# Expert rows scaled in place on ScalarE and summed by accumulating transposes, one pair of rows behind the dot products

## The chip, the cores and the metric

One core of one Trainium2 chip runs the whole program. The metric is the device time of one execution in microseconds (us), lower is better. TensorE (PE) multiplies, VectorE (DVE) and ScalarE (ACT) work on tiles of 128 partitions, GpSimd (POOL) issues the gathers, SyncE (SP) issues the other loads and the stores.

## What is computed

The program is two network blocks on 512 tokens of width 1024. The change touches only the last part, a layer of product-key experts and the final norm:

```python
PEER_HEADS, PEER_KEYS, PEER_TOPK = 8, 128, 16

def peer(hn, w_q, sub_keys, u_emb, v_emb):
    ...
    s_top, i_top = lax.top_k(s, PEER_TOPK)
    ...
    best, pos = lax.top_k(cand.reshape(B, T, PEER_HEADS, n_cand), PEER_TOPK)
    experts = jnp.take_along_axis(cand_idx.reshape(B, T, PEER_HEADS, n_cand), pos, axis=-1)
    gates = jax.nn.softmax(best, axis=-1).astype(hn.dtype)
    ...
    def chunk(args):
        xc, ec, gc = args
        u = u_emb[ec]
        a = jax.nn.gelu(jnp.einsum('nd,nkd->nk', xc, u))
        return jnp.einsum('nk,nkd->nd', gc * a, v_emb[ec])
...
    h = h + peer(rmsnorm(h, peer_norm_g[l]), peer_w_q[l], peer_sub_keys[l], peer_u[l], peer_v[l])
    return rmsnorm(h, final_norm_g)
```

Each token has 8 heads of 16 experts. An expert is a row u (dotted with the token) and a row v (added to the token with the weight gate x gelu(dot)).

## The kernel before

The engines run instruction lists written out by hand and wait for each other on semaphores. The stage of the change is the last one, from about 1263 us on.

Tokens lie in 4 tiles of 128. An **item** n (32 of them) is one head of one tile; `ITEM_TILE` says which. Each item has 16 **rows**: row i gathers, for each of the 128 tokens of the tile, its expert's u and v together (2 x 1024 f32, 8 KB for each partition, 1 MB for a row). So there are 512 gathers. POOL issues them in order (L2465), each into one of the buffers `ROW[ROW_PLACE[i]]`. There are 7 buffers for rows 0 to 69 (used in turn, i mod 7), 9 for rows 70 to 204 and 14 from row 205 on, because the space of the others is still in use. The gather of a row waits until the row that last lay in its buffer has been summed (`row_used`).

Rows go in **batches** b of two (the last four alone); q is the batch's number in its item, 0 to 7. What each engine does in batch b:

- DVE: `dots(b)` (L2305), one instruction for a row; in batches of odd q a piece of the selection of the experts of item n+2 (`best_keys` at q = 1 and 3, `best_pairs` at 5, `experts` at 7); `weigh(b)` (L2314), gate times gelu.
- ACT: `activate(b)` (L1626), the gelu; `diagonals(b)` (L1635), for each row a diagonal matrix, the identity scaled with the row's 128 weights.
- PE: `weighted_rows(b)` (L1232), for each row two matmuls of the diagonal with the two halves of v, accumulated in PSUM over the 128 rows of a tile; the trace has each of them as two records. Between batches PE does query matmuls for later items, and in the first 80 batches the memory attention and its output projection for the tokens of tiles 2 and 3 (`second_half`).

The residual of each tile lies token by token in `HTT`, put there by transposes on PE (`token_major`, L1187) and copies on ACT. When a tile's sum is full, `add_y` on DVE adds it to `HTT`; the final norm follows, and SP stores the tile. For the last tile this stands at the program's end as a chain of small steps.

In between, SP loads blocks of 2 MB of query weights (L552).

Of the kernel before, what the change touches and what calls it, by code (L numbers as in the profile page):

```python
# [67 lines left out]
ROW_KB = [48, 56, 64, 72, 80, 16 * FREE_SLOT, 16 * FREE_SLOT + 8, 40, 160, 176, 184, 32, 96, 112]  # L68
# [59 lines left out]
def build(nc, a, out):  # L128
# [8 lines left out]
    with ctx:  # L137
# [37 lines left out]
        def sm(n):  # L175
# [108 lines left out]
        HTT_A, HTT_B = area(120, 2, D), area(16 * QUERY_SLOT, 2, D)  # L284
        HNT_A, HNT_B = area(144, 2, D), area(16 * QUERY_SLOT + 8, 2, D)
        HTT = [HTT_A[:, 0, :], HTT_A[:, 1, :], HTT_B[:, 0, :], HTT_B[:, 1, :]]
# [18 lines left out]
        LAST_G = HNT[2]  # L305

# [5 lines left out]
        DIAG = [area(93 + i / 2, P) for i in range(4)]  # L312
# [56 lines left out]
            gelu_done wgt_ready diag_ready y_full y_free fin_sq fin_sqrt fin_ready  # L369
# [143 lines left out]
        j_tx = [[J.take(k) for k in (0, 3, 5, 7)]]  # L513
# [13 lines left out]
        j_tx.append([J.take(k) for k in (5, 6, 5, 6)])  # L527
        j_th.append([J.take(k) for k in (7, 5, 6, 7)])

# [8 lines left out]
        @block.sync  # L538
        def _(sp):
            sp.dma_start(vec[:, :], a["vec"]).then_inc(S["small_loaded"], 16)  # L540
            sp.dma_start(rows[:, :], a["rows"]).then_inc(S["small_loaded"], 16)
            sp.dma_start(ident[:, :], a["ident"]).then_inc(S["small_loaded"], 16)

            def load(b, slot):
                sp.dma_start(slots[slot].rearrange("p a k m -> p (a k m)"), a["weights"][b, :, :])\
                  .then_inc(w_full[slot], 16)

            def load_queries(m):
                if m:
                    sp.wait_ge(S["pq_used"], m)  # L550
                assert HEAD_OF[2 * [n for n in range(8) if load_of(n) == m][-1]] // 2 == QUERY_LOADS[m]
                sp.dma_start(PQW[:, :, :, :].rearrange("p a k m -> p (a k m)"), a["weights"][N_RING + QUERY_LOADS[m], :, :])\  # L552
                  .then_inc(S["pq_full"], 16)

            for b in range(N_RING):
                if b == 4:
                    sp.dma_start(X[:, :, :].rearrange("p a b -> p (a b)"), a["xin"]).then_inc(S["inputs_loaded"], 16)
                if b == N_RING - 1:
                    load_queries(0)
                if b >= 4:  # L560
                    sp.wait_ge(S["w_used"], max([c for c in range(b) if BLOCK_SLOT[c] == BLOCK_SLOT[b]], default=first_block["out2"] + 1) + 1)
                load(b, BLOCK_SLOT[b])

            for m in range(1, 5):
                load_queries(m)
            sp.wait_ge(S["y_free"], 2)
# [7 lines left out]
            sp.dma_start(out[3 * P:4 * P, :], HTT[3][:, :]).then_inc(S["out_stored"], 16)  # L574
            sp.wait_ge(S["out_stored"], 64)
# [3 lines left out]
        def _(pe):  # L579
# [639 lines left out]
            def weighted_rows(b):  # L1219

                for i in BATCHES[b]:
# [7 lines left out]
                    pe.wait_ge(row_full[ROW_PLACE[i]], 16 * ROW_USE[i])  # L1229
                    pe.wait_ge(S["diag_ready"], i + 1)  # L1230
                    for q in range(2):
                        ins = mm(bank(j_y[t][q]), DIAG[i % 4], ROW[ROW_PLACE[i]][:, D + 512 * q:D + 512 * q + 512],  # L1232
                                 start=first, stop=last)
                        if last:
                            done(ins, j_y[t][q])
                    if last:
                        pe.wait_ge(bank_full[j_y[t][1][0]], j_y[t][1][1])
                        pe.sem_inc(S["row_used"], 1)
                    else:
                        ins.then_inc(S["row_used"], 1)  # L1240

            def second_half(b):
# [13 lines left out]
                if e + 5 <= b < e + 9:  # L1256
                    t, q = divmod(b - e - 5, 2)
                    token_major(j_tx[1][b - e - 5], XB, 4 * q, t)
# [32 lines left out]
            token_major(j_tx[0][0], X, 0, 0)  # L1291
            first_scores(1)
            for m in range(1, 4):
                token_major(j_tx[0][m], X, 4 * (m % 2), m // 2)
# [6 lines left out]
            for n in range(ITEMS):  # L1301
                for q, b in enumerate(ITEM_BATCHES[n]):
                    weighted_rows(b)
                    if n % 2 == 0 and n // 2 + 2 < HEADS2:
# [3 lines left out]
                    second_half(b)  # L1308


        @block.scalar
        def _(act):
# [290 lines left out]
            for k in range(KC):  # L1603
                read_out(act, [j_mo[0][k]])
                fn(SQA[:, k, :], X[:, k, 0:HL], ACT.Square).then_inc(S["squared"], 1)
# [22 lines left out]
            def diagonals(b):  # L1628

                act.wait_ge(S["wgt_ready"], b + 1)  # L1630
                for i in BATCHES[b]:
                    if i >= 4:
                        act.wait_ge(S["row_used"], i - 3)
                    n, e = divmod(i, 16)
                    fn(DIAG[i % 4], ident[:, :], ACT.Copy, scale=GATES[:, n, e:e + 1]).then_inc(S["diag_ready"], 1)  # L1635

            def square(t):

                act.wait_ge(S["y_free"], t + 1)
                fn(JUNK[:, :], HTT[t][:, :], ACT.Square, accum_out=fsq[:, t:t + 1]).then_inc(S["fin_sq"], 1)  # L1640
# [6 lines left out]
            def second_half(b):  # L1647
# [18 lines left out]
                if e + 8 <= b < e + 12:  # L1666
                    t, q = divmod(b - e - 8, 2)
                    copy_out(j_tx[1][b - e - 8], HTT[2 + t][:, 512 * q:512 * q + 512])
# [11 lines left out]
            copy_out(j_tx[0][0], HTT[0][:, 0:512])  # L1680
            copy_out(j_sc0[1], S4[:, 1, :], 256)
            for m in range(1, 4):
                copy_out(j_tx[0][m], HTT[m // 2][:, 512 * (m % 2):512 * (m % 2) + 512])
# [9 lines left out]
            for n in range(ITEMS):  # L1693
                for q, b in enumerate(ITEM_BATCHES[n]):
# [7 lines left out]
                    diagonals(b)  # L1702
# [8 lines left out]
                    second_half(b)  # L1711
            fn(spare_col[:, :], eps_col[:, :], ACT.Abs_reciprocal_sqrt)
            for q in range(2):
                act.wait_ge(S["last_sum"], q + 1)
                fn(JUNK[:, 512 * q:512 * q + 512], HTT[3][:, 512 * q:512 * q + 512], ACT.Square, accum_out=last_sq[:, q:q + 1])\
# [9 lines left out]
            fn(HTT[3][:, 512:D], LAST_G[:, 512:D], ACT.Copy, scale=frt[:, 3:4]).then_inc(S["fin_ready"], 1)  # L1725
# [3 lines left out]
        def _(dve):  # L1729
# [463 lines left out]
            for c in range(8):  # L2193
                j = j_mo[0][c]
                full(dve, j)
                freed(v.tensor_tensor(X[:, c, 0:HL], bank(j, HL), X[:, c, 0:HL], ALU.add), j)
# [3 lines left out]
            rms_apply(RSA[:, :], "peer_g", X, HA, HL)  # L2200
# [115 lines left out]
            def add_y(t):  # L2316

                for q in range(2):
                    full(dve, j_y[t][q])
                freed(v.tensor_tensor(HTT[t][:, 0:512], HTT[t][:, 0:512], bank(j_y[t][0]), ALU.add), j_y[t][0])  # L2320
                freed(v.tensor_tensor(HTT[t][:, 512:D], HTT[t][:, 512:D], bank(j_y[t][1]), ALU.add), j_y[t][1])
                read_out(dve, j_y[t])
                dve.sem_inc(S["y_free"], 1)

            def finish(k, first, last):

                r = slice(first, last)
                dve.wait_ge(S["fin_sqrt"], k + 1)
                link(v.reciprocal(frt[:, r], frt[:, r]))
                link(v.tensor_scalar(fsq[:, r], fsq[:, r], 1.0 / D, EPS, ALU.mult, ALU.add))  # L2330
                link(newton(frt[:, r], fsq[:, r], ftmp[:, r]))
                for t in range(first, last):
                    v.scalar_tensor_tensor(out=HTT[t][:, :], in0=HTT[t][:, :], scalar=frt[:, t:t + 1], in1=FING[:, :],
                                           op0=ALU.mult, op1=ALU.mult).then_inc(S["fin_ready"], 1)
# [3 lines left out]
            read_out(dve, j_th[0] + j_tx[0])  # L2338
            for n in range(ITEMS):
                for q, b in enumerate(ITEM_BATCHES[n]):  # L2340
                    if (n, q) == (16, 0):
                        read_out(dve, j_th[1] + j_tx[1])
# [15 lines left out]
                    second_half(b)  # L2358
            for q in range(2):
                half = slice(512 * q, 512 * q + 512)  # L2360
                full(dve, j_y[3][q])
                v.tensor_tensor(HTT[3][:, half], HTT[3][:, half], bank(j_y[3][q]), ALU.add).then_inc(S["last_sum"], 1)
            for q in range(2):
                half = slice(512 * q, 512 * q + 512)
                dve.wait_ge(S["last_sum"], q + 1)
                v.tensor_tensor(LAST_G[:, half], HTT[3][:, half], FING[:, half], ALU.mult).then_inc(S["last_gain"], 1)
# [6 lines left out]
            v.tensor_scalar(HTT[3][:, 0:512], LAST_G[:, 0:512], frt[:, 3:4], None, ALU.mult).then_inc(S["fin_ready"], 1)  # L2373
# [3 lines left out]
        def _(pool):  # L2377
# [67 lines left out]
            read_out(pool, j_tx[0])  # L2445
            for i in range(N_ROWS):
# [5 lines left out]
                else:  # L2452
# [3 lines left out]
                    elif kb == 80 or kb < 32:  # L2456
                        pool.wait_ge(S["w_used"], N_RING - 2)
                    elif kb in (176, 184):
                        pool.wait_ge(S["mem_o_used"], 2)
                    elif kb in (32, 112):  # L2460
                        pool.wait_ge(S["h_ready"], 56)
                        read_out(pool, j_tx[1])
# [146 lines left out]
```

## Time and profile before

| | |
|---|---|
| median of 3 runs | 2612.52 us (2611.61 to 2614.7) |
| span of the profiled execution, first to last instruction | 2610.4 us |
| median less that span | 2.1 us |
| busy share of the span: PE, DVE, ACT, POOL | 89%, 55%, 26%, 23% |
| chain that ended last: PE, DMA, DVE | 55%, 32%, 8% |
| DMA bandwidth, mean over the span | 251 GB/s |

The profiled execution has no time of its own beside its span; the 2.1 us stand for what lies around it. Busy shares are means over stages with different limits. The chain that ended last is followed back from the last instruction, at each step to what released it.

### The profile page before, as it was taken

Reading aid. Unit: us, or ns where it says so; the run is one execution under the profiler, and the core shown is the slowest. Engines: PE = TensorE matmul, PEld = TensorE weight load, DVE = VectorE, ACT = ScalarE, POOL = GpSimd, SP = SyncE. Lnnn points to the kernel's source line nnn. Section 1 sums busy time; section 2 is a strip of 40 time slices with the busy share of each in tenths; the row PEclk is TensorE's granted clock in tenths of the full one; section 3 lists DMA queues with packets and bytes.
Section 4 is the critical chain, followed back from the end, with each engine's and each line's share of the span. In section 5 each row is a group of like instructions: output and inputs, shape, how many; then the busy total and the mean of one; then the engine's idle time right before and its main releaser. Section 6 shows DMA issues by size and latency. Waiting matters only on the chain.

```text
span 2610.4 us, 23382 instructions
## 1 busy us (share of the span) xinstructions
PE 2315.4 (89%) x7780; PEld 1235.5 (47%) x7780; DVE 1432.9 (55%) x3734; ACT 682.3 (26%) x1633; POOL 606.6 (23%) x566
## 2 busy tenths in 40 slices
PE   7999999999999989899988998898878878788886
PEld 3456554456554465458644444444334333343332
DVE  0010332055540966421776777787777677677775
ACT  2010013126320145412343222233222232222222
POOL 0002000010000000000244434445434444344441
PEclk8999999999999989999999999999999999999989
DMA  8101423100112100140699999999999999999996
GB/s 339 65 33 65 194 101 125 37 28 1 40 65 97 69 33 33 36 175 33 251 406 393 415 421 422 421 411 421 421 421 421 422 421 421 423 421 421 422 421 274
DMA packets 83798, 655.09 MB, mean 251 GB/s; under 512 B 9394, under 2 KB 9682, under 8 KB 11362
## 3 DMA queue, kind: packets, MB, share of 16 engines
q0 software_dynamic: 75760, 549.07, 50.9%
q1 hardware_dynamic: 7922, 104.55, 10.3%
q8 instruction: 64, 1.05, 0.2%
q14 instruction: 52, 0.43, 0.0%
HBM read 651.48 MB, written 2.10 MB: 250 GB/s over the span
## 4 chain that ended last, share of the span: by engine, by line
PE 55%; DMA 32%; DVE 8%; issue 2%; ACT 2%; POOL 0%; SPq 0%; DVEq 0%; POOLq 0%; ACTq 0%; PEldq 0%
DMA arena<-in_peer_uv,newton 30%; PE psum L596 21%; PE psum L1232 10%; PE psum L682 3%; PE psum L1108 2%; DVE arena L2305 2%; DMA arena<-in_weights 2%; PE psum L1173 1%; PE psum L836 1%; PE psum L890 1%; PE psum L1044 1%; DVE arena L2283 1%; PE psum L1201 1%; DVE small L2284 1%; PE psum L844 1%
## 5 line engine op out<-in xcount | busy, mean ns | idle before, releaser
L1232 PE MATMUL psum<-arena 128*128 128x512 f32 x2048 | 966.6, 620 | 212.3 <-ACT arena L1635 209.6
L2305 DVE CUSTOM_DVE_ANT_0 arena<-arena 128x1024 f32<-128x1024 f32 x512 | 620.8, 1224 | 283.6 <-DMA arena<-in_peer_uv,newton 279.9
L2465 POOL DMA_INDIRECT arena<-in_peer_uv,newton x512 | 564.3, 1102 | 834.7 <-PE psum L1232 709.9
L1232 PEld LDWEIGHTS psum<-arena 128*128 128x128 f32 x2048 | 394.0, 198 | 696.4 <-issue 691.8
L596 PE MATMUL psum<-arena 128*128 128x512 f32 (+2 forms) x1440 | 551.2, 544 | 10.6 <-ACT arena L1385 5.2
L596 PEld LDWEIGHTS psum<-arena 128*128 128x128 f32 (+1 forms) x1440 | 271.1, 189 | 287.8 <-issue 276.6
L1317 ACT ACTIVATE arena<-psum 128x512 f32<-128x512 f32 (+10 forms) x316 | 167.3, 546 | 661.4 <-PE psum L596 306.9
L1635 ACT ACTIVATE arena<-ident,newton 128x128 f32<-128x128 f32 x512 | 177.8, 394 | 266.6 <-DVE newton L2314 264.5
L1626 ACT ACTIVATE arena<-arena 128x2 f32<-128x2 f32 (+1 forms) x258 | 52.5, 203 | 659.3 <-DVE arena L2305 659.2
L1201 PE MATMUL psum<-arena 128*128 128x256 f32 x480 | 122.3, 380 | 1.9 <-DMA arena<-in_weights 1.5
L1201 PEld LDWEIGHTS psum<-arena 128*128 128x128 f32 x480 | 91.0, 190 | 63.2 <-issue 54.4
L682 PE MATMUL psum<-arena 128*128 128x512 f32 x192 | 85.2, 606 | 2.6 <-DMA arena<-in_weights 2.3
L2052 DVE SCALAR_TENSOR_TENSOR arena<-arena,vec 128x512 f32<-128x512 f32 x120 | 80.9, 749 | 0.0
L2381 POOL DMA_DIRECT2D arena<-in_sub_keys x1 | 0.5, 534 | 320.7 <-PE psum L1108 320.7
L2314 DVE TENSOR_TENSOR newton<-newton,arena 128x2 f32<-128x2 f32 (+1 forms) x258 | 42.0, 163 | 49.2 <-ACT arena L1626 44.9
L682 PEld LDWEIGHTS psum<-arena 128*128 128x128 f32 x192 | 37.2, 195 | 49.9 <-issue 46.9
L1173 PE MATMUL psum<-arena 128*128 128x256 f32 x256 | 60.4, 379 | 0.3 <-PE psum L1173 0.3
L1883 DVE TENSOR_SCALAR newton<-psum 128x512 f32<-128x512 f32 (+1 forms) x11 | 6.5, 594 | 96.4 <-PE psum L663 88.5
L1108 PE MATMUL psum<-arena 128*128 128x256 f32 x256 | 57.0, 379 | 0.9 <-ACT arena L1317 0.9
L1173 PEld LDWEIGHTS psum<-arena 128*128 128x128 f32 x256 | 48.3, 190 | 18.2 <-issue 13.1
L1108 PEld LDWEIGHTS psum<-arena 128*128 128x128 f32 x256 | 48.4, 190 | 8.2 <-issue 1.7
L2402 POOL TENSOR_TENSOR arena<-arena 128x768 f32<-128x768 f32 x4 | 7.2, 1804 | 193.3 <-ACT arena L1317 193.3
(318 smaller groups left out, 2034.2 us busy)
## 6 DMA issues: line engine op xcount, KB each, us to landing
arena<-in_weights SPq DMA_DIRECT2D x47, 2048.0 KB, 8.6
arena<-in_peer_uv,newton POOLq DMA_INDIRECT x512, 24.9
arena<-in_xin SPq DMA_DIRECT2D x1, 3072.0 KB, 27.8
arena<-in_fnet_w POOLq DMA_DIRECT2D x1, 2048.0 KB, 20.1
arena<-in_cmp_w POOLq DMA_DIRECT2D x1, 2048.0 KB, 7.5
out<-arena SPq DMA_DIRECT2D x4, 512.0 KB, 11.8
arena<-in_pool_band POOLq DMA_DIRECT2D x1, 1280.0 KB, 9.7
arena<-in_dft_l POOLq DMA_DIRECT2D x1, 1028.0 KB, 12.1
```

The source lines that it names most:

```text
L596: ins = mm(bank(j, n, p1=m), w[:, k, 0:m], src[:, k, lo:lo + n], start=(k == 0), stop=(k == kc - 1))
L682: ins = mm(bank(j), H[:, k, t * P:(t + 1) * P], w[:, :, k, :], start=(k == 0), stop=(k == KC - 1))
L1108: ins = mm(bank(j, HL), w[:, c % 4, k, :], HM[:, s, k, :], start=(k == 0), stop=(k == KC - 1))
L1173: ins = mm(bank(j, HL), w[:, c % 4, k, :], MO[:, s, k, :], start=(k == 0), stop=(k == KC - 1))
L1201: ins = mm(bank(j, HL, HL * p), PQW[:, 2 * (hp % 2) + p, k, :], (HA, HB)[s][:, k, :], start=(k == 0), stop=(k == KC - 1))
L1232: ins = mm(bank(j_y[t][q]), DIAG[i % 4], ROW[ROW_PLACE[i]][:, D + 512 * q:D + 512 * q + 512], start=first, stop=last)
L1317: ins = fn(dst, bank(j, n, lo, p0, p1), func)
L1626: fn(x, x, ACT.Gelu_apprx_tanh).then_inc(S["gelu_done"], 1)
L1635: fn(DIAG[i % 4], ident[:, :], ACT.Copy, scale=GATES[:, n, e:e + 1]).then_inc(S["diag_ready"], 1)
L2052: ins = v.scalar_tensor_tensor(out=CACC[:, c, :], in0=src, scalar=w, in1=CACC[:, c, :], op0=ALU.mult, op1=ALU.add)
L2305: v.tensor_tensor_reduce(out=u, in0=u, in1=HNT[ITEM_TILE[i // 16]][:, :], scale=1.0, scalar=0.0, op0=ALU.mult, op1=ALU.add, accum_out=DOTS ...
L2465: g.indirect_dma_start(out=ROW[ROW_PLACE[i]][:, :], out_offset=None, in_=a["peer_uv"], in_offset=bass.IndirectOffsetOnAxis(ap=IDX[:, n, e: ...
```

## The change

The weight now goes onto the row itself. ACT multiplies the v half of the row's buffer in place (`scale_rows`, 128x1024 for a row), and PE adds the row to PSUM by eight accumulating 128x128 transposes against the identity, so the sum stands feature by feature. The residual is left feature by feature too (`XA` for tiles 0 and 1, `XB` for 2 and 3). When a tile is full, its sum is copied to SBUF, and residual and sum are transposed together into a PSUM bank (`turn_x`, `turn_y`). `HTT`, its transposes (`j_tx`) and the diagonals go. `weigh` and `scale_rows` of batch b-1 stand in batch b, behind `dots(b)` and the piece of selection there. The 14th buffer lies elsewhere. The stores of tiles 0 to 2 read 512-byte pieces.

```diff
-    HTT_A, HTT_B = area(120, 2, D), area(16 * QUERY_SLOT, 2, D)
+    XA = area(120, KC, HL)
+    TOKEN = [(XA, XA, XB, XB)[t][:, :, t % 2 * P:(t % 2 + 1) * P] for t in range(4)]
...
# SyncE
-                sp.dma_start(out[t * P:(t + 1) * P, :], HTT[t][:, :]).then_inc(S["out_stored"], 16)
+                sp.dma_start(out[t * P:(t + 1) * P, :].rearrange("t (k d) -> t k d", k=KC), TOKEN[t]).then_inc(S["out_stored"], 16)
...
# TensorE
-                    pe.wait_ge(row_full[ROW_PLACE[i]], 16 * ROW_USE[i])
-                    pe.wait_ge(S["diag_ready"], i + 1)
+                    pe.wait_ge(S["row_scaled"], i + 1)
                     for q in range(2):
-                        ins = mm(bank(j_y[t][q]), DIAG[i % 4], ROW[ROW_PLACE[i]][:, D + 512 * q:D + 512 * q + 512],
-                                 start=first, stop=last)
+                        for m in range(4):
+                            lo = D + (4 * q + m) * P
+                            ins = mm(bank(j_y[t][q], P, m * P), ROW[ROW_PLACE[i]][:, lo:lo + P], ident[:, :],
+                                     start=(first and m == 0), stop=last, is_transpose=True, skip_group_check=True)
...
+            def turn_y(t):
+
+                for q in range(2):
+                    if t == 3 and q == 0:
+                        pe.wait_ge(S["last_sum"], 1)
+                    else:
+                        pe.wait_ge(S["y_out"], 2 * t + q + (t < 3))
+                    for m in range(4):
+                        ins = mm(bank(j_turn[t][q], P, m * P), TOKEN[t][:, 4 * q + m, :], ident[:, :],
+                                 start=False, stop=True, is_transpose=True, skip_group_check=True)
+                    done(ins, j_turn[t][q])
...
# ScalarE
-            def diagonals(b):
+            def scale_rows(b):
 
                 act.wait_ge(S["wgt_ready"], b + 1)
                 for i in BATCHES[b]:
-                    if i >= 4:
-                        act.wait_ge(S["row_used"], i - 3)
                     n, e = divmod(i, 16)
-                    fn(DIAG[i % 4], ident[:, :], ACT.Copy, scale=GATES[:, n, e:e + 1]).then_inc(S["diag_ready"], 1)
+                    v_row = ROW[ROW_PLACE[i]][:, D:2 * D]
+                    fn(v_row, v_row, ACT.Copy, scale=GATES[:, n, e:e + 1]).then_inc(S["row_scaled"], 1)
...
-                    diagonals(b)
+                    if b:
+                        scale_rows(b - 1)
...
# VectorE
                     dots(b)
                     if n + 2 < ITEMS and q in (1, 3):
                         best_keys(n + 2, q // 2)
...
-                    weigh(b)
-                    if q == 1 and n - 1 in TILE_LAST:
-                        add_y(ITEM_TILE[n - 1])
+                    if b:
+                        weigh(b - 1)
...
+            weigh(len(BATCHES) - 1)
+            full(dve, j_y[3][0])
+            dve.wait_ge(S["x_turned"], 7)
+            v.tensor_copy(TOKEN[3][:, 0:4, :], bank(j_y[3][0]).rearrange("p (a b) -> p a b", b=P)).then_inc(S["last_sum"], 1)
```

DVE at the end of item 0's batch 1 and in its batch 2 (q = 1 and 2) before: the selection piece of q = 1 (MAX to MAX_INDEX), then the weights (L2314) of the batch dotted just ahead of it, then two dot products (L2305, each with a row that reads its sum) and their weights.

```order
L2249 MAX small<-arena 128x8
L2250 MAX_INDEX small<-small,arena 128x8
L2314 TENSOR_TENSOR newton<-newton,arena 128x2
L2305 ISA arena<-arena 128x1024
L2305 ISA arena 128x1
L2305 ISA arena<-arena 128x1024
L2305 ISA arena 128x1
L2314 TENSOR_TENSOR newton<-newton,arena 128x2
```

DVE from the program's first dot products on after the change (L2348 are the dots, L2357 the weights):

```order
L2348 ISA arena<-arena 128x1024
L2348 ISA arena 128x1
L2348 ISA arena<-arena 128x1024
L2348 ISA arena 128x1
L2348 ISA arena<-arena 128x1024
L2348 ISA arena 128x1
L2348 ISA arena<-arena 128x1024
L2348 ISA arena 128x1
L2306 COPY arena<-arena 128x256
...
L2293 MAX_INDEX small<-small,arena 128x8
L2357 TENSOR_TENSOR newton<-newton,arena 128x2
```

Four dots and a whole piece of selection now stand ahead of the first weights, which are those of rows 0 and 1; before, they stood behind the first two dots.

ACT at the same place before (L1626 gelu, L1635 the diagonals of a batch):

```order
L1626 ACT_TABLE_LOAD
L1626 ACTIVATE arena<-arena 128x2
L1635 ACTIVATE arena<-ident,newton 128x128 x2
L1626 ACTIVATE arena<-arena 128x2
L1635 ACTIVATE arena<-ident,newton 128x128 x2
```

And after the change (L1646 gelu, L1654 the scaling of two rows):

```order
L1646 ACT_TABLE_LOAD
L1646 ACTIVATE arena<-arena 128x2 x2
L1654 ACTIVATE arena<-arena,newton 128x1024 x2
L1646 ACTIVATE arena<-arena 128x2
L1654 ACTIVATE arena<-arena,newton 128x1024 x2
```

Two gelus stand ahead of the first scaling, and a scaling is eight times as wide as a diagonal.

## Rows read from the trace of the kernel before

**Rows 1.** Windows of the three buffer stages: us, busy by engine, clock, DMA share, GB/s

```profile
1290.00:1453.00 163.00, 145.43 (x424) 78.03 (x423) 119.96 (x330) 55.87 (x140) 67.76 (x61) 0.97 1.00 401
1453.00:1793.00 340.00, 298.70 (x841) 153.50 (x840) 258.47 (x704) 96.59 (x259) 148.37 (x136) 0.98 1.01 419
1793.00:2585.00 792.00, 642.25 (x1541) 294.82 (x1540) 572.78 (x1527) 207.45 (x560) 339.35 (x307) 0.95 1.01 421
```

**Rows 2.** Gathers issued, median us to landing: first, row 21, then the three stages

```profile
arena<-in_peer_uv,newton POOLq DMA_INDIRECT x1, 5.6
...
arena<-in_peer_uv,newton POOLq DMA_INDIRECT x1, 6.9
...
arena<-in_peer_uv,newton POOLq DMA_INDIRECT x61, 8.9
...
arena<-in_peer_uv,newton POOLq DMA_INDIRECT x136, 13.7
...
arena<-in_peer_uv,newton POOLq DMA_INDIRECT x307, 26.6
```

**Rows 3.** Chain that ended last, from row 23's dot to row 31's gather

```profile
1335.23 1.25 DVE arena L2305 x2
...
1339.51 3.67 PE psum L1232 x8
...
1346.90 8.37 DMA arena<-in_peer_uv,newton
```

**Rows 4.** Timeline of DVE: selection pieces of q = 1 and 7, rows 7 and 67

```profile
1282.13 0.29 DVE L2263 COPY arena<-arena 128x256 f32<-128x256 f32 x1
...
1284.16 0.16 DVE L2314 TENSOR_TENSOR newton<-newton,arena 128x2 f32<-128x2 f32 x1
...
1292.59 1.23 DVE L2305 CUSTOM_DVE_ANT_0 arena<-arena 128x1024 f32<-128x1024 f32 x1 [1.26 <-DMA arena<-in_peer_uv,newton]
...
1313.01 1.23 DVE L2305 CUSTOM_DVE_ANT_0 arena<-arena 128x1024 f32<-128x1024 f32 x1 [1.81 <-DMA arena<-in_peer_uv,newton]
...
1314.16 0.42 DVE L2282 TENSOR_TENSOR arena<-small,vec 128x256 f32<-128x256 f32 x1
...
1317.65 0.16 DVE L2314 TENSOR_TENSOR newton<-newton,arena 128x2 f32<-128x2 f32 x1
...
1455.70 1.23 DVE L2305 CUSTOM_DVE_ANT_0 arena<-arena 128x1024 f32<-128x1024 f32 x1 [1.26 <-DMA arena<-in_peer_uv,newton]
```

**Rows 5.** ACT groups from 1262 us on, by form: busy, mean ns

```profile
L1640 ACT ACTIVATE arena<-arena 128x1024 f32<-128x1024 f32 x3 | 3.1, 1047 | 0.0
...
L1725 ACT ACTIVATE arena<-arena,small 128x512 f32<-128x512 f32 x1 | 0.7, 723 | 0.9 <-DVEq L2371 0.9
```

**Rows 6.** Timeline: transposes on PE, a batch's matmuls, then POOL; diagonals on ACT

```profile
1254.71 3.22 PE L1187 MATMUL psum<-ident,arena 128*128 128x128 f32 x28
...
1280.51 5.37 PE L1232 MATMUL psum<-arena 128*128 128x512 f32 x8 [2.92 <-ACT arena L1635]
...
1284.36 0.69 ACT L1635 ACTIVATE arena<-ident,newton 128x128 f32<-128x128 f32 x2 [1.91 <-DVE newton L2314]
...
1286.15 0.94 POOL L2465 DMA_INDIRECT arena<-in_peer_uv,newton  x1 [1.56 <-PE psum L1232]
```

**Rows 7.** Windows: PE busy and granted clock in ten sparse microseconds

```profile
1420.00:1430.00 10.00, 3.88 (x14) 2.24 (x14) 6.50 (x18) 0.90 (x3) 1.89 (x2) 0.74 1.01 426
```

**Rows 8.** End of the chain that ended last

```profile
2569.91 29.65 DMA arena<-in_peer_uv,newton
...
2601.69 0.14 issue
...
2602.96 0.70 DVE arena L2362
...
2603.68 0.73 ACT arena L1715 x2
...
2606.68 0.72 ACT arena L1725
```

More of the change, by code:

```diff
@@ L526, in build @@
         j_rms_pe.append(J.take(7))
-        j_tx.append([J.take(k) for k in (5, 6, 5, 6)])
         j_th.append([J.take(k) for k in (7, 5, 6, 7)])
+        j_turn = [[J.take(5), J.take(6)] for _ in range(4)]
         first_block, at = {}, 0
@@ L1303, in _ @@
                     weighted_rows(b)
+                    if n in TILE_LAST and q == 4:
+                        turn_x(ITEM_TILE[n])
+                    if n - 1 in TILE_LAST and q == 1:
+                        turn_y(ITEM_TILE[n - 1])
                     if n % 2 == 0 and n // 2 + 2 < HEADS2:
@@ L1604, in _ @@
                 read_out(act, [j_mo[0][k]])
-                fn(SQA[:, k, :], X[:, k, 0:HL], ACT.Square).then_inc(S["squared"], 1)
+                fn(SQA[:, k, :], XA[:, k, :], ACT.Square).then_inc(S["squared"], 1)
             root(j_rms_pe[0], RSA[:, :], HL)
@@ L1701, in _ @@
                         topk_exp(n + 2)
-                    diagonals(b)
+                    if b:
+                        scale_rows(b - 1)
+                    if n - 1 in TILE_LAST and q == 1:
+                        y_out(ITEM_TILE[n - 1])
+                    if n - 1 in TILE_LAST and q == 2:
+                        token_out(ITEM_TILE[n - 1])
                     if n % 2 == 1 and n // 2 + 2 < HEADS2:
@@ L1711, in _ @@
                     second_half(b)
+            scale_rows(len(BATCHES) - 1)
             fn(spare_col[:, :], eps_col[:, :], ACT.Abs_reciprocal_sqrt)
+            y_out(3, 1)
             for q in range(2):
-                act.wait_ge(S["last_sum"], q + 1)
-                fn(JUNK[:, 512 * q:512 * q + 512], HTT[3][:, 512 * q:512 * q + 512], ACT.Square, accum_out=last_sq[:, q:q + 1])\
+                full(act, j_turn[3][q])
+                fn(JUNK[:, 512 * q:512 * q + 512], bank(j_turn[3][q]), ACT.Square, accum_out=last_sq[:, q:q + 1])\
                     .then_inc(S["last_sq"], 1)
@@ L2314, in weigh @@
                 v.tensor_tensor(gate, gate, DOTS[:, i:i + k], ALU.mult).then_inc(S["wgt_ready"], 1)
[L2316 to L2323, printed above, removed]
             def finish(k, first, last):
@@ L2328, in finish @@
                 dve.wait_ge(S["fin_sqrt"], k + 1)
+                dve.wait_ge(S["tok_ready"], last)
                 link(v.reciprocal(frt[:, r], frt[:, r]))
@@ L2358, in _ @@
                     second_half(b)
+            weigh(len(BATCHES) - 1)
+            full(dve, j_y[3][0])
+            dve.wait_ge(S["x_turned"], 7)
+            v.tensor_copy(TOKEN[3][:, 0:4, :], bank(j_y[3][0]).rearrange("p (a b) -> p a b", b=P)).then_inc(S["last_sum"], 1)
             for q in range(2):
                 half = slice(512 * q, 512 * q + 512)
[L2361 to L2366, printed above, removed]
+                full(dve, j_turn[3][q])
+                dve.wait_ge(S["last_sq"], q + 1)
+                v.tensor_tensor(LAST_G[:, half], bank(j_turn[3][q]), FING[:, half], ALU.mult).then_inc(S["last_gain"], 1)
             dve.wait_ge(S["last_root"], 2)
```

78 lines of the change are left out of this document (44 added, 34 removed).

## The prediction

> **What bounds the kernel now.** I read the windows of the gather stage first. From 1453 us on, the DMA engines are busy all the time (share 1.01) at 419 to 421 GB/s, while PE, DVE and ACT all have idle time [rows 1]. A gather is 1.049 MB, so at 421 GB/s a row costs 2.49 us, whatever the engines do. There a change on the engines can neither gain nor lose, as long as the buffers come back in time. From 1290 to 1453 us, the stretch with 7 buffers, the rate is 401 GB/s: over 163 us that is 163 x (1 - 401/421) = 7.7 us less than full speed.
>
> The second view is the time from the issue of a gather to its landing [rows 2]. The very first gather, with nothing ahead of it, takes 5.6 us. In the three stretches the medians are 8.9, 13.7 and 26.6 us. What exceeds 5.6 us is queueing, and that is the kernel's reserve: by so much a gather could be issued later and still land on time. The reserve is 3.3 us with 7 buffers, 8.1 with 9, 21 with 14.
>
> The third view is the chain that ended last. In the 7-buffer stretch it runs dot, selection, PE, then the gather that waited for the buffer (8.37 us), and then the next dot [rows 3]. So there the loop over the buffers is already close to setting the pace, and this is where the change has to be judged.
>
> **The change part by part.**
>
> *The buffers are held longer.* Before, the weights of batch b came behind its own dots. Now they come behind the dots of batch b+1 and the selection piece there. Take the quads of rows 4k to 4k+3: batch q even has rows 4k and 4k+1, batch q odd has 4k+2 and 4k+3. Row 4k is now weighed after the dot of row 4k+3 and a selection piece. Its buffer takes, with 7 buffers, the gather of row 4k+7. Row 4k+7 is the last row of the next quad. So the program now holds a loop that advances four rows for each turn, from the landing of 4k+3 to the landing of 4k+7:
>
> - from the start of a dot to the next DVE instruction 1.15 us (1313.01 to 1314.16) [rows 4]
> - the selection piece 2.03 us at q = 1 (1282.13 to 1284.16) and 3.49 at q = 7 (1314.16 to 1317.65) [rows 4]; the two others lie between, so I take the middle, 2.76
> - from the weights' start on DVE to ACT's start 0.20 (1284.16 to 1284.36) [rows 4, 6]
> - scaling 128x1024 on ACT, which the trace does not show. Below stands a square of the same width, 1.05 us; above, twice the scaled copy of 512 columns, 1.45 [rows 5]. One instruction pays its start once, so I take 1.14
> - from ACT to PE 0.14 [rows 8]
> - eight transposes: 28 of them took 3.22 us [rows 6]; with some 0.28 for the last to drain, one is 0.109, and eight are 7 x 0.109 + 0.28 = 1.04
> - from PE's end to POOL 0.27 (1280.51 + 5.37 to 1286.15) [rows 6]
> - issue to landing 5.6 with an empty queue [rows 2], and 0.02 to the dot.
>
> The sum is 12.32 us for four rows. The DMA needs 4 x 2.49 = 9.96 for them. So the DMA runs dry for at least 2.4 us in each quad. The same loop before went over six rows (the weights of 4k+2 came right behind the dot and selection of 4k+3, and 4k+2 frees the buffer for 4k+9): with about 0.4 for a diagonal and 1.9 for a row's matmuls it costs 12.4 against 14.9, and had 2.5 us to spare.
>
> Upper ends: row 21's gather took 6.9 us although the DMA had little queued [rows 2], which adds 1.3. And the transposes can run at half clock, which adds 8 x 0.109 = 0.87. That gives 14.5. On the clock the trace shows this: where PE was busy only 3.88 of 10 us the granted clock averaged 0.74 [rows 7], that is a mixture of 2.4 and 1.2 GHz, while the stretches as a whole have 0.97 [rows 1]. In the new loop PE does some 4 us of transposes and 2 to 4 us of other work in about 13 us, with waits between, so I count half of the 0.87, and 0.4 for the landing. The loop then takes 13.2 us.
>
> The Trainium skill ("TensorE: Matmul & The Clock Gate", Part 1, the HAM clock gate) says that the array's clock drops to half after an idle window and comes back only under sustained work, so that a loop of bursts and waits can stay cold. By that rule alone all transposes would be cold and the loop would take 13.6 us, 6 us more in sum. The trace agrees that sparse stretches lose clock, but not all of it.
>
> Row 7's dot starts at 1292.59 and row 67's at 1455.70 [rows 4]: 163.1 us for 15 turns. Now 15 x 13.2 = 198.0, so **+34.9 us**; with 12.32 it is 184.8 (+21.7), with 14.5 it is 217.5 (+54.4).
>
> *A weight block in that stretch.* One 2 MB load passes there, 5.0 us of DMA at 421 GB/s. It is already in the 163.1, and the dry times can take some of it: 0 to +5 on top, I take +2.5.
>
> *9 and 14 buffers.* With 9, row 4k frees the gather of row 4k+9, six rows from 4k+3: 13.2 against 14.9, or 13.9 with the longest selection. That fits, but the reserve is only as large as it was with 7 buffers, when 7.7 us were lost in 163. For 340 us this bounds it by 0 and +16; I take +3. With 14 buffers the loop has 11 rows, 27.4 us, and nothing changes: the 163 us that PE loses there, ACT's wider work (1.1 against 0.4 us in 2.49 us) and the transposes of finished tiles all lie beside a saturated DMA. Should that cover go, PE's saving would be 0.8 us for a row.
>
> *The start.* The removed transposes and copies of the residual stand beside the selection of item 0, which releases the first gather. Nothing there.
>
> *The stores* of tiles 0 to 2, 1.5 MB in all, read 512-byte pieces. At full speed they are 3.7 us of a saturated DMA; at worst twice that. Between 0 and +3.7, I take +1.5.
>
> *The tail.* The last landing is at 2569.91 + 29.65 = 2599.56, and the last instruction of the chain ends at 2606.68 + 0.72, 7.8 us later [rows 8]; the store follows. Now, from the landing: dot, gelu and the weights 1.7 us as before; ACT still scales row 510 ahead of row 511, so the scaling ends at 3.7; the first four transposes 0.14 + 0.6, so 4.4; the DVE copy of 512 columns as the addition before, 0.70 [rows 8], 5.15; four transposes of the sum, 5.9; the squares of both halves, 0.73 each [rows 8], with a small step of 0.3 between, 7.7; the root, 8.0, the gain behind the second square, 8.4, four small DVE steps, 9.2, and the scaling 0.72 [rows 8]: 9.95. That is +2.1, up to +3.5 at half clock; I take **+2.5**.
>
> Sum: 34.9 + 2.5 + 3 + 1.5 + 2.5 = +44.4. On the span of 2610.4 us that is 2654.8. The median of the runs stands 2.1 us above that span, so the forecast is **2657 us**. The low ends give +21.7 + 2.1 = 23.8 (2636), the high ends 54.4 + 5 + 16 + 3.7 + 3.5 = 82.6 (2695).
>
> **The rivals.**
>
> *The DMA hides it (no change).* If the buffers still came back in time with 7, only tail and stores remain: 2612.5 + 4 = 2616.5, within 0.2% (5.2 us), about what a measurement of this kernel can tell from no change. For it speaks the share of 1.00 and the median of 8.9 to landing; against it the 12.32, of which no term can be hidden, since each waits for the one before. It holds if the loop takes less than 9.96. Chance 0.10.
>
> *PE is what slows the 7-buffer stretch (faster).* PE is busy 145 of 163 us there [rows 1], and the chain goes through its matmuls (3.67 us for a batch [rows 3]), which become some 2.0. If the buffers came back sooner on balance, the 7.7 us would be won: 2612.5 - 7.7 + 4 = 2609 at the least, and a little less if the tail costs nothing, 2605. It would have to gain more on PE than the 4.97 us by which two more rows delay the weights; a row's matmuls give back 0.9. Chance 0.05.
>
> *9 buffers starve too (much slower).* If the loop takes more than 14.9 us, for instance 15.9 with all upper ends and later issue, then 22 turns of six rows add 22, and the 7-buffer stretch adds 75: 2612.5 + 75 + 22 + 6 = 2715. Chance 0.07.
>
> **How the numbers follow.** The forecast has 0.78, and its own range is 2636 to 2695, with the ends unlikely to fall together. The range of 2630 to 2692 leaves out the three rivals and the forecast's last few us, some 2 in 10. Slower by over 0.2% are forecast and starving, 0.85; same 0.10; faster 0.05.
>
> **What would show it.** In the trace after, gathers in the 7-buffer stretch land about 6 us after issue, not 8.9; the DMA share there falls from 1.00 to about 0.8, and GB/s to some 330; DVE waits for landings there, most before the last row of a quad; the dots of rows 7 and 67 lie 185 to 217 us apart. Time to landing is about 8 to 10 us with 9 buffers, and from row 205 on all is as before at 421 GB/s. The chain's tail is 2 to 3 us longer. The forecast is wrong if the share stays at 1.00 in that stretch, or if scaling or an accumulating transpose has a price far from its neighbour's.

## The result, and the profile after

The changed kernel takes 2664.14 us (median of 4 runs, 2662.73 to 2669.61), the kernel before 2612.35 us beside it: a ratio of 1.0198, 95% interval [1.0186, 1.0211]. It is slower by 51.8 us. The profiled execution has a span of 2667.8 us, 57.4 more than that of before.

The page shows where the work went: PE is less busy, ACT more, and PE's transposes now wait mainly for the scaling on ACT. Columns as on the page: busy us, mean ns | idle before, releaser.

```profile
PE 2058.0 (77%) x9860; PEld 1457.6 (55%) x9860; DVE 1419.4 (53%) x3727; ACT 1053.7 (39%) x1638; POOL 606.7 (23%) x566
...
L1232 PE MATMUL psum<-ident,arena 128*128 128x128 f32 x4096 | 676.9, 334 | 527.4 <-ACT arena L1654 526.9
...
L1654 ACT ACTIVATE arena<-arena,newton 128x1024 f32<-128x1024 f32 x512 | 558.5, 1137 | 229.5 <-DVE newton L2357 229.5
```

The windows of the three buffer stages, after, with the columns of [rows 1]:

```profile
1290.00:1499.00 209.00, 125.58 (x687) 111.53 (x686) 123.20 (x337) 101.95 (x144) 72.41 (x63) 0.77 0.85 322
1499.00:1848.00 349.00, 229.72 (x1329) 202.08 (x1327) 254.34 (x700) 187.95 (x251) 144.09 (x134) 0.83 0.99 404
1848.00:2640.00 792.00, 480.42 (x2812) 431.93 (x2812) 562.96 (x1522) 432.01 (x568) 340.92 (x309) 0.81 1.01 421
```

With 7 buffers the DMA has fallen from 401 to 322 GB/s and its share from 1.00 to 0.85. With 9 it has 404 instead of 419, which at a share of 0.99 is easily overlooked. With 14 it is as before. PE's busy share fell from 89%, 88% and 81% to 60%, 66% and 61%, and that brought nothing.

The gathers of the same three stages, after, with their median from issue to landing, as in [rows 2]:

```profile
arena<-in_peer_uv,newton POOLq DMA_INDIRECT x64, 7.7
...
arena<-in_peer_uv,newton POOLq DMA_INDIRECT x133, 9.5
...
arena<-in_peer_uv,newton POOLq DMA_INDIRECT x309, 22.1
```

The timeline of DVE, after, at the dots of rows 7, 67 and 204, as in [rows 4]:

```profile
1297.55 1.23 DVE L2348 CUSTOM_DVE_ANT_0 arena<-arena 128x1024 f32<-128x1024 f32 x1 [1.23 <-DMA arena<-in_peer_uv,newton]
...
1500.80 1.23 DVE L2348 CUSTOM_DVE_ANT_0 arena<-arena 128x1024 f32<-128x1024 f32 x1 [3.52 <-DMA arena<-in_peer_uv,newton]
...
1865.00 1.22 DVE L2348 CUSTOM_DVE_ANT_0 arena<-arena 128x1024 f32<-128x1024 f32 x1
```

From these starts the 57.4 us divide by stage. The table holds every kernel of the study, in us of its profiled execution, from the dots of the rows named (DVE's timeline); the tail is from row 511's dot to the end. Ratios to the kernel before, from the timed runs, stand in the last column.

| kernel | row 7 at | 7 to 67 | 67 to 204 | 204 to 511 | tail | ratio |
|---|---|---|---|---|---|---|
| before | 1292.6 | 163.1 | 351.7 | 792.2 | 10.9 | |
| the change | 1297.6 | 203.3 | 364.2 | 790.0 | 12.8 | 1.0198 |
| E1 no lag | 1296.4 | 160.7 | 351.7 | 791.3 | 13.2 | 1.0007 |
| E2 lag alone | 1296.9 | 214.9 | 357.4 | 792.3 | 12.3 | 1.0236 |
| E3 lag, weights first | 1296.1 | 179.3 | 353.2 | 791.6 | 13.9 | 1.0104 |
| E4 no lag, weights first | 1294.8 | 158.7 | 351.4 | 790.9 | 13.2 | 0.9986 |
| E5 before, weights first | 1296.3 | 160.4 | 352.4 | 792.1 | 10.9 | 0.9989 |
| E6 before, 8 buffers | 1296.4 | 160.9 | 351.5 | 792.3 | 10.9 | 1.0000 |
| E7 lag from row 70 on | 1295.3 | 160.0 | 360.4 | 789.8 | 12.8 | 1.0020 |
| E8 before, 7 buffers | 1297.6 | 162.2 | 356.6 | 792.4 | 10.9 | 1.0021 |
| E9 lag, 8 buffers | 1292.7 | 201.3 | 401.2 | 791.8 | 12.8 | 1.0355 |

So the change adds 5.0 us ahead of row 7, 40.1 with 7 buffers, 12.5 with 9, -2.2 with 14 and 1.9 in the tail. The 5.0 are scatter between executions and not the change: kernels that leave everything ahead of row 7 alone start it anywhere from 1292.6 (before) to 1297.6 (E8), and E9, which has the changed beginning, at 1292.7. The seven-buffer column scatters too, by about 2 us: E6 does nothing there, and has 160.9 against 163.1.

**The loop with 7 buffers.** The chain that ended last, after, from row 7's dot on, two turns (start, us, what):

```profile
1297.55 1.23 DVE arena L2348 x2
...
1301.28 1.16 ACT arena L1654
...
1302.48 1.11 PE psum L1232 x8
...
1303.85 5.54 DMA arena<-in_peer_uv,newton
...
1309.40 1.23 DVE arena L2348 x2
...
1313.76 1.16 ACT arena L1654
...
1314.95 1.99 PE psum L1232 x8
...
1317.20 6.48 DMA arena<-in_peer_uv,newton
...
1323.70 1.23 DVE arena L2348 x2
```

It is the loop of the prediction, link by link: dot and selection on DVE, one scaling, one row of transposes, one gather, and again. The first turn takes 11.85 us, the second 14.30. The chain goes round 15 times up to row 67, and each time passes through one row's transposes and one landing.

**The loop with 9 buffers.** The same view further on:

```profile
1704.17 1.23 DVE arena L2348 x2
...
1709.06 1.16 ACT arena L1654
...
1710.26 3.23 PE psum L1232 x16
1713.49 1.27 PE psum L1200 x4
1714.76 0.89 PE psum L1232 x8
...
1715.91 9.38 DMA arena<-in_peer_uv,newton
...
1725.31 1.28 DVE arena L2348 x2
```

Here is a loop that the prediction did not have. From 1704.17 to 1725.31, 21.14 us, DVE begins eight rows, for which the DMA needs 8 x 2.49 = 19.9. What stands before the gather is 11.74 us: the last dot of a quad, selection, weights and one scaling, then sixteen transposes of rows 4k and 4k+1, query matmuls queued behind them on PE, eight transposes of row 4k+2. Its buffer takes row 4k+11, the last row of the quad after next. POOL's timeline, after, shows how the gathers go out there, eight of them from 1712.06 on and then the next:

```profile
1712.06 1.59 POOL L2499 DMA_INDIRECT arena<-in_peer_uv,newton  x1 [4.53 <-PE psum L1232]
...
1725.33 0.95 POOL L2499 DMA_INDIRECT arena<-in_peer_uv,newton  x1 [0.30 <-issue]
1732.53 0.94 POOL L2499 DMA_INDIRECT arena<-in_peer_uv,newton  x1 [6.25 <-PE psum L1232]
```

Eight gathers go out in 13.3 us, and then none for 7.2 us. When the chain's gather goes out at 1715.91, three before it have still to land: those issued at 1706.58, 1712.06 and 1713.96 take 10.0, 8.0 and 8.8 us to landing.

**The tail**, the chain's end after, beside [rows 8]:

```profile
2655.03 1.25 DVE arena L2348 x2
...
2657.59 1.71 PE psum L1232 x12
...
2659.33 0.70 DVE arena L2396
...
2660.77 0.70 ACT arena L1758 x2
...
2664.04 0.72 ACT arena L1768
```

From the last dot to the end of the last scaling on the chain it is now 9.73 us.

### The profile page after: what moved, and what is told of

Its sections match the earlier page's. It is cut to its first block, busy times and chain, and to the rows that moved or that the text cites. A ratio compares the mean times of both kernels' runs of the same rounds, so it can differ in the third digit from the quotient of the medians.

```text
span 2667.8 us, 26784 instructions
## 1 busy us (share of the span) xinstructions
PE 2058.0 (77%) x9860; PEld 1457.6 (55%) x9860; DVE 1419.4 (53%) x3727; ACT 1053.7 (39%) x1638; POOL 606.7 (23%) x566
## 4 chain that ended last, share of the span: by engine, by line
PE 49%; DMA 32%; DVE 11%; ACT 4%; issue 2%; POOL 1%; SPq 0%; DVEq 0%; POOLq 0%; ACTq 0%; PEldq 0%
DMA arena<-in_peer_uv,newton 31%; PE psum L595 21%; PE psum L1232 6%; PE psum L681 3%; DVE arena L2348 3%; ACT arena L1654 3%; PE psum L1107 2%; PE psum L1172 1%; DMA arena<-in_weights 1%; PE psum L835 1%; PE psum L889 1%; PE psum L1043 1%; PE psum L843 1%; PE psum L856 1%; POOL arena L2499 1%
## 5 line engine op out<-in xcount | busy, mean ns | idle before, releaser
L1232 PE MATMUL psum<-ident,arena 128*128 128x128 f32 x4096 | 676.9, 334 | 527.4 <-ACT arena L1654 526.9
L1232 PEld LDWEIGHTS psum<-ident,arena 128*128 128x128 f32 x4096 | 609.0, 176 | 604.8 <-ACT arena L1654 574.4
L2348 DVE CUSTOM_DVE_ANT_0 arena<-arena 128x1024 f32<-128x1024 f32 x512 | 621.7, 1224 | 380.9 <-DMA arena<-in_peer_uv,newton 378.4
L1654 ACT ACTIVATE arena<-arena,newton 128x1024 f32<-128x1024 f32 x512 | 558.5, 1137 | 229.5 <-DVE newton L2357 229.5
L1646 ACT ACTIVATE arena<-arena 128x2 f32<-128x2 f32 (+1 forms) x258 | 52.4, 203 | 353.6 <-DVE arena L2348 350.6
L1200 PE MATMUL psum<-arena 128*128 128x256 f32 x480 | 141.8, 426 | 0.5 <-PE psum L1107 0.3
L1200 PEld LDWEIGHTS psum<-arena 128*128 128x128 f32 x480 | 96.4, 222 | 10.7 <-issue 1.0
L681 PE MATMUL psum<-arena 128*128 128x512 f32 x192 | 84.9, 604 | 5.2 <-DMA arena<-in_weights 4.9
L1383 ACT ACTIVATE arena<-arena 128x512 f32<-128x512 f32 (+1 forms) x28 | 14.3, 564 | 142.6 <-DVE arena L1916 142.6
L681 PEld LDWEIGHTS psum<-arena 128*128 128x128 f32 x192 | 37.1, 194 | 52.2 <-issue 47.2
L1172 PE MATMUL psum<-arena 128*128 128x256 f32 x256 | 63.5, 393 | 0.3 <-PE psum L1172 0.3
L1107 PE MATMUL psum<-arena 128*128 128x256 f32 x256 | 57.0, 379 | 0.9 <-ACT arena L1337 0.9
L1107 PEld LDWEIGHTS psum<-arena 128*128 128x128 f32 x256 | 48.4, 190 | 8.2 <-issue 1.7
L1172 PEld LDWEIGHTS psum<-arena 128*128 128x128 f32 x256 | 48.4, 199 | 6.2 <-issue 0.7
L2007 DVE TENSOR_REDUCE small<-psum 128x1 f32<-128x768 f32 x32 | 30.6, 957 | 39.6 <-PE psum L836 38.6
## 6 DMA issues: line engine op xcount, KB each, us to landing
arena<-in_fnet_w POOLq DMA_DIRECT2D x1, 2048.0 KB, 19.9
```

The source lines that it names most:

```text
L681: ins = mm(bank(j), H[:, k, t * P:(t + 1) * P], w[:, :, k, :], start=(k == 0), stop=(k == KC - 1))
L1107: ins = mm(bank(j, HL), w[:, c % 4, k, :], HM[:, s, k, :], start=(k == 0), stop=(k == KC - 1))
L1172: ins = mm(bank(j, HL), w[:, c % 4, k, :], MO[:, s, k, :], start=(k == 0), stop=(k == KC - 1))
L1200: ins = mm(bank(j, HL, HL * p), PQW[:, 2 * (hp % 2) + p, k, :], (HA, HB)[s][:, k, :], start=(k == 0), stop=(k == KC - 1))
L1232: ins = mm(bank(j_y[t][q], P, m * P), ROW[ROW_PLACE[i]][:, lo:lo + P], ident[:, :], start=(first and m == 0), stop=last, is_transpose=True ...
L1646: fn(x, x, ACT.Gelu_apprx_tanh).then_inc(S["gelu_done"], 1)
```

## The experiments

Two parts of the change were taken apart first: how a row is scaled and summed, and how far behind the dots that happens.

**E1, no lag.** The changed kernel with the scaling, transposes and layout kept, but each batch weighed and scaled in itself:

```diff
-                    if b:
-                        scale_rows(b - 1)
+                    scale_rows(b)
...
-                    if b:
-                        weigh(b - 1)
+                    weigh(b)
```

> Theory (the weights one batch behind hold the buffers too long): the loop goes over six rows again and costs 12.3 to 13.2 us against 14.9, so the 7-buffer stretch takes about 163 us and the time is 2610 to 2620 us. Rival (the wide scaling, the transposes and the half clock are the price): the holding does not matter, and the time stays above 2640 us.

Measured: 2615.53 us, ratio 1.0007 [0.9998, 1.0016]. The rival is out. The window from 1295 to 1450 us of E1 has 405 GB/s at a granted clock of 0.86:

```profile
1295.00:1450.00 155.00, 107.61 (x637) 93.61 (x636) 114.32 (x318) 96.49 (x136) 65.66 (x59) 0.86 1.00 405
```

Scaled rows on ACT, eight transposes a row and the lower clock cost nothing while the buffers come back in time; what they leave is the longer tail.

**E2, the lag alone.** The kernel before, diagonals and all, with only the weights put one batch behind:

```diff
-                    diagonals(b)
+                    if b:
+                        diagonals(b - 1)
...
-                    weigh(b)
+                    if b:
+                        weigh(b - 1)
```

> Theory (lag): with diagonals and matmuls the loop over four rows costs 12.4 us against 10.0, so this kernel loses about what the change lost: 2648 to 2668 us. Rival (scaling, transposes, clock): none of them is in here, so the time is within 5 us of 2612.

Measured: 2675.7 us, ratio 1.0236 [1.022, 1.0252]. The theory's direction holds and its 2648 to 2668 is missed from above: the lag alone costs more than the whole change. The chain of E2 shows why:

```profile
1300.67 0.41 ACT arena L1635
...
1301.21 3.65 PE psum L1232 x4
...
1305.12 5.61 DMA arena<-in_peer_uv,newton
```

A diagonal is 0.75 us shorter than a scaling, but the wide matmuls of one row take 3.65 us on this piece of the chain, and 1.97 to 3.77 (3.1 in the mean) over its first fourteen turns, where eight transposes took 1.11 to 1.99 (1.82 in the mean). So inside this loop the transposes are a help.

With 9 buffers the lag alone costs less than half of what the change lost there: 357.4 us against 351.7, or 5.7 of 12.5. The DMA moves 406 GB/s, with a median of 8.8 us to landing:

```profile
1500.00:1800.00 300.00, 261.69 (x716) 134.29 (x717) 218.24 (x601) 77.83 (x216) 126.95 (x114) 0.97 0.99 406
```

E1, with scaling and transposes and no lag, loses nothing there (351.7 us, 421 GB/s):

```profile
1500.00:1800.00 300.00, 202.42 (x1188) 176.08 (x1188) 228.70 (x627) 172.05 (x226) 131.22 (x121) 0.85 1.01 421
```

So 6.8 of the 12.5 come only where lag and scaling are together.

**E3, weights first.** The changed kernel with its lag, but `weigh(b - 1)` right behind `dots(b)` and ahead of the selection (and `scale_rows(b - 1)` ahead of `topk_exp` on ACT):

```diff
                     dots(b)
+                    if b:
+                        weigh(b - 1)
                     if n + 2 < ITEMS and q in (1, 3):
...
-                    if b:
-                        weigh(b - 1)
```

> Theory (lag and selection in one loop): without the selection's 2.76 us the loop over four rows costs 9.6 us at full clock and 10.4 at half, against 10.0: 2614 to 2630 us. Rival (two more rows' landing is by itself the price, wherever the selection stands): above 2645 us.

Measured: 2641.07 us, ratio 1.0104 [1.0088, 1.0119], between the two. From row 7 to 67 it takes 179.3 us: so moving the selection out of the loop gives back 24.0 of the loss, and the other 18.6 (against E1's 160.7) stay. By the sum without selection the loop had room: from the dot to the issue of the gather is 4.1 us, and with a landing of 5.6 that would be 9.7. The chain of E3:

```profile
1331.90 1.25 DVE arena L2348 x2
1333.17 0.20 ACT arena L1646
1333.37 1.05 ACT arena L1654
...
1334.55 1.21 PE psum L1232 x8
...
1336.02 7.91 DMA arena<-in_peer_uv,newton
...
1343.95 1.25 DVE arena L2348 x2
```

The landing did not come down to 5.6; it is 7.91 here (6.03 to 7.91 in the four turns from 1320.58 on), and the turn 12.05. This is the first sign that the time to landing is not a reserve that can be used up. With 9 buffers E3 has 353.2 us, so of the 12.5 all but 1.5 are gone, although the lag is still there.

**E4, no lag and weights first**: E1 with `weigh(b)` directly behind `dots(b)` and `scale_rows(b)` directly behind `activate(b)`.

```diff
                     dots(b)
+                    weigh(b)
...
                     activate(b)
+                    scale_rows(b)
```

> Theory: no lag and no selection ahead of the weights leave the loop over six rows at about 9.9 us against 14.9, the largest reserve; the 7.7 us that the kernel before loses in the 7-buffer stretch come back in part: 2603 to 2615 us. Rival (scaling, transposes, clock): above 2640 us.

Measured: 2609.82 us, ratio 0.9986 [0.9977, 0.9995]. It is inside the theory's range, and the fastest kernel of the study, by 0.14% against before, about the size of what can be told.

**E5, the kernel before with weights first**: the same move there, `weigh(b)` ahead of the selection and `diagonals(b)` ahead of `topk_exp`.

```diff
                     dots(b)
+                    weigh(b)
...
-                    weigh(b)
```

> The kernel before with its weights and diagonals ahead of the selection piece. Theory (in the 7-buffer stretch the time from landing to the next issue sets the rate): the loop over six rows falls from 12.4 to 9.6 us against 14.9, gathers have 10 to 11 us to landing instead of 8.9, and some 4 us come back: 2607 to 2611 us. Rival (PE, busy 145 of 163 us there, is what slows that stretch): no gain, 2612 to 2616 us, and only the kernel with transposes can be faster.

Measured: 2612.08 us, ratio 0.9989 [0.998, 0.9998]: on the edge between the two. Gathers land 9.8 us after issue from 1295 to 1450 us, short of the theory's 10 to 11. Its 160.4 us with 7 buffers are not other than E6's 160.9, where that stage is unchanged. Whether the move itself gains anything stays open; the ratios of E4 and E5 amount to 3.7 and 2.9 us.

Then the nine buffers, where the loss of 12.5 us had been put at 3.

**E6, the kernel before with 8 buffers** for rows 70 to 204:

```diff
-        return (7, 8, 0, 1, 2, 3, 4, 5, 6)[(i - 70) % 9]
+        return (7, 0, 1, 2, 3, 4, 5, 6)[(i - 70) % 8]
```

> The kernel before with 8 buffers instead of 9 for rows 70 to 204. As the prediction counts (all that exceeds 5.6 us to landing is reserve): landing falls from 13.7 to 11.2 us, 5.6 of reserve are left, and the time stays within 2 us of 2614. Rival (the rate falls gradually below some 13 us to landing, as 10.8 us went with 413 GB/s and 13.7 with 419): 340 us at about 414 instead of 419 GB/s, 3 to 7 us slower.

Measured: 2614.12 us, ratio 1.0 [0.9991, 1.0009]. Window and landing of E6:

```profile
1460.00:1800.00 340.00, 298.76 (x838) 153.09 (x837) 259.59 (x709) 96.46 (x258) 150.61 (x136) 0.98 1.01 419
...
arena<-in_peer_uv,newton POOLq DMA_INDIRECT x136, 11.0
```

A buffer less takes 2.8 us from the time to landing (13.8 before in the same window) and nothing from the rate; the rival's gradual loss is out. Down to 11.0 us it is a reserve, as the prediction counted it.

**E7, the lag from row 70 on**: the changed kernel without lag up to batch 34, and with it behind:

```diff
-                    if b:
+                    if b < 35:
+                        weigh(b)
+                    elif b > 35:
                         weigh(b - 1)
```

(and `scale_rows` likewise).

> The changed kernel with the lag only from batch 35 on, that is without it in the 7-buffer stretch. Theory (each stretch loses by its own reserve): the 40 us of the first stretch go, the 12.5 us of the 9-buffer stretch and the 2 us of the tail stay: 2624 to 2632 us. Rival (what is lost behind row 70 is the first stretch's disorder carried on): 2613 to 2620 us.

Measured: 2620.31 us, ratio 1.002 [1.0006, 1.0035], just between the two. By stages it is clear: 360.4 us from row 67 to 204, 8.8 more than before, with no loss ahead of it (160.0). So the loss with 9 buffers is a loss of its own. The window shows 407 GB/s with landings of 9.5 us:

```profile
1460.00:1800.00 340.00, 223.41 (x1308) 193.35 (x1307) 250.35 (x685) 185.68 (x248) 144.01 (x129) 0.83 1.00 407
...
arena<-in_peer_uv,newton POOLq DMA_INDIRECT x129, 9.5
```

A theory offered itself here: that a gather loses rate once it lands some 9 us after its issue, whatever the engines do. E8 and E9 try it from two sides.

**E8, the kernel before with 7 buffers** up to row 204:

```diff
-        return (7, 8, 0, 1, 2, 3, 4, 5, 6)[(i - 70) % 9]
+        return i % 7
```

> The kernel before with 7 buffers up to row 204 instead of 7 and then 9; no lag, no scaling. Theory, that a gather loses rate as soon as it lands about 9 us or less after its issue, whatever the engines do: from the dot of row 67 to that of row 204 360 to 367 us (351.7 before), median to landing 8.8 to 9.6 us, 400 to 408 GB/s, time 2621 to 2631 us. Rival, that the loss with 9 buffers in the changed kernel comes from its transposes at half clock and not from the time to landing: 351 to 355 us there, 415 GB/s or more, time 2612 to 2617 us.

**E9, the changed kernel with 8 buffers** there (the edit of E6).

> The changed kernel with 8 buffers instead of 9 for rows 70 to 204. Theory, that a loop over eight rows paces this stretch (dot of the last row of a quad, selection, weights, scaling, sixteen transposes, query matmuls, then the transposes of the next row, about 12 us without the landing): the last row of the quad after next now waits for one row of transposes more, 0.9 us in 8 rows, of which a shorter landing gives some back: from row 67 to row 204 368 to 382 us (364.2 with 9), 385 to 398 GB/s, median to landing 8.3 to 9.0 us, time 2667 to 2684 us. Rival, that a buffer less takes a whole row's 2.5 us from the time to landing, 9.5 to 7.0, so that the rate falls to 300 GB/s or so: 420 us or more there, time above 2710 us.

Measured: E8 2620.75 us, ratio 1.0021 [1.0011, 1.003], and 356.6 us from row 67 to 204; E9 2704.44 us, ratio 1.0355 [1.0329, 1.038], and 401.2 us. Each is between its theory and its rival. Windows and landing of E8:

```profile
1295.00:1450.00 155.00, 139.76 (x408) 75.24 (x407) 114.72 (x315) 54.75 (x135) 66.32 (x59) 0.98 1.00 404
...
1500.00:1800.00 300.00, 263.46 (x729) 133.70 (x728) 226.51 (x618) 85.61 (x228) 127.92 (x115) 0.97 1.00 409
...
arena<-in_peer_uv,newton POOLq DMA_INDIRECT x115, 9.0
```

and of E9:

```profile
1500.00:1800.00 300.00, 195.16 (x1060) 170.98 (x1059) 194.93 (x531) 142.39 (x190) 116.45 (x103) 0.80 0.95 365
...
arena<-in_peer_uv,newton POOLq DMA_INDIRECT x103, 9.0
```

This settles one thing: both have a median of 9.0 us to landing, and one moves 409 GB/s, the other 365. The median to landing does not set the rate, and it is no measure of the reserve.

Nor does the unevenness of the issues by itself. In those 300 us the kernel before and E8 have 8 gaps of over 4.5 us between two issues, of 121 and 115 gathers; the changed kernel has 18 of 114, E9 22 of 103 (counted in POOL's timeline). That looks like a cause, but E1 has 17 of 121 and loses nothing, and E2 has 3 of 114 and moves 406 GB/s, against 404 in the changed kernel.

What E9's rate does follow is its loop. On its chain the dots at 1650.02 and 1717.92 are 24 rows and three turns apart, 22.6 us for eight rows, and eight gathers in 22.6 us are 371 GB/s. So the mechanism of E9's theory holds, with its size too small. E8 has no such loop: from 1640 to 1720 us 44% of its chain is PE's L1232, several batches of matmuls one after the other. The two differ in more than their issues, so they do not show at which time to landing a loss begins.

## Why the prediction was right, and where it was off

**The main step held.** That the weights move behind two more dots and a selection piece, that the buffers close a loop of four rows, and that the DMA runs dry in it, is what the chain shows. E1 takes only the lag away, and with it goes the loss; E2 adds only the lag, and the loss is there.

**The loop of 13.2 us** measured 203.25 / 15 = 13.55, the weight block among it. Of the 15 landings on the chain after, 14 average 5.87 us against the 6.0 taken. The other, at 1450.44, takes 9.52: the weight block was issued at 1443.92 and landed 12.1 us later, so this gather shares the DMA with it. That is 3.65 us for the block (+2.5 taken), and (203.25 - 3.65) / 15 = 13.31 for the loop. The scaling is 1.16 against 1.14. The transposes are where the prediction chose too low: of the 15 rows of transposes on the chain, 12 take 1.96 to 1.99 us, two 1.11 and one 1.33. Their mean is 1.82, and 1.04 with half of 0.87 made 1.48. That the loop still comes out 0.1 from the forecast is in part luck: the landings are 0.13 shorter than taken, and the step from ACT to PE is 0.04 on all but one turn against 0.14. So 37.4 for loop and block became 40.1.

Here the Trainium skill ("TensorE: Matmul & The Clock Gate", Part 1, the HAM clock gate) was the better guide for this loop: by its rule that work in bursts can stay cold all turns would be at half clock, and 12 of 15 are. The granted clock of the stage, 0.77, is still a mixture of 1.2 and 2.4 GHz: in the two turns shown above it is 1.00 while the transposes take 1.11 us, and 0.50 while they take 1.99.

**The term of the nine buffers was mis-sized: +3 taken, +12.5 measured**, inside its bound of 16. Two steps failed. The prediction had no loop over eight rows; it took row 4k's buffer (six rows), and the chain goes through row 4k+2's. There 11.7 us ahead of the issue and 9.4 behind it make 21.1 for eight rows, against 19.9. E3 bears this out: it keeps the lag, takes the selection out from ahead of the weights, and 11.0 of the 12.5 us come back.

The other step is "What exceeds 5.6 us is queueing, and that is the kernel's reserve". E6 shows that it works down to 11.0 us. But the loop that paces the stage contains a landing of 9.4 us and not of 5.6, with three earlier gathers still to land, so the queue is a part of the loop and not a reserve beside it. Why the landing on the chain stays at that length is not shown; bunched issues were a candidate, and E1 and E2 speak against them as the cause of the loss. Nor is it shown why lag and scaling together cost more than each alone. E7, the same program behind row 70, loses 8.8 us there instead of 12.5, so differences of some 4 us between single profiles should not be read closely.

**The stores** (+1.5) and all else behind row 204 are measured together, and that stage is 2.2 us shorter instead. No run singles the stores out, and the doubled time that gave their upper end comes from no row. The other kernels with transposes have 789.8 to 791.8 there, those with diagonals 792.1 to 792.4. This small difference is in all of them, and its cause stays open. The 163 us that the prediction lets PE lose there come from no row shown either, and nothing hangs on them. **The tail** measured +1.9 against +2.5.

**Sum.** +44.4 forecast and +51.8 between the medians. Of the profiled executions' 57.4, the terms are off by +2.7 (loop and block), +9.5 (nine buffers), -3.7 (stores) and -0.6 (tail), and 5.0 are the later start that is not the change.

**The rivals.** That the DMA hides it is out: the share fell to 0.85. That PE had slowed the first stretch is out too: PE's busy time there fell to 125.6 of 209 us and the stage grew longer, and in E1 PE is busy for 107.6 of 155 us where E8, with the matmuls of before, has 139.8 of 155, at the same 404 to 405 GB/s. Starving with 9 buffers, priced at 22 us, happened at about half that, and by a loop over eight rows, not by the six that it was priced for.

**Of the signs named beforehand**, the dots of rows 7 and 67 lie 203.3 apart (185 to 217), the share is 0.85 and the rate 322 (0.8 and 330), the landing with 9 buffers is 9.5 (8 to 10), and 421 GB/s return from row 205 on. DVE waits most before the last row of a quad, 42 of some 73 us between rows 8 and 67. The tail's 1.9 us are just short of the 2 to 3 named. The median landing with 7 buffers is 7.7 and not 6: the gathers on the chain, such as those shown from 1303.85 and 1317.20, land in 6, the ones queued behind them later.

## What to carry to other kernels

A stage that is put behind another holds its buffers longer: write down the loop from landing to reuse, count how many rows it advances and compare its length with the DMA's time for them; a step like the selection that stands inside the loop costs its full length there. Do it for each buffer of a period and not only for the first one, since the one that waits for a second piece of work on a shared engine can close a longer loop. Don't take the median time from issue to landing for slack: put into the loop the landing that the gather on the chain has, with those still queued ahead of it, and not that of an empty queue. Neither the median nor the gaps between issues told here what a stage would lose.

## What the hardware showed that was not expected

The rate of the gathers does not follow from the time to landing alone: at a median of 9.0 us it was 409 GB/s in E8 and 365 in E9, and at 11.0 in E6 419, as much as at 13.8.

The same eight accumulating transposes take 1.11 us or 1.99 on consecutive turns of one loop, at a granted clock of 1.00 and 0.50, and one row's wide matmuls 1.97 to 3.77 in E2's loop; yet over long stretches at a granted clock of 0.81 to 0.86 nothing was lost: with 14 buffers after the change and in E1 the DMA moved 405 to 421 GB/s.
